# ScalarE and VectorE: two weight tiles split ahead of the rows at the start of an expert item

### Which function is being tuned?

```python
def swiglu_2(h, w_gate, w_up, w_down):
    return (jax.nn.silu(h @ w_gate) * (h @ w_up)) @ w_down

def moe_swiglu(h, router, w_gate, w_up, w_down):
    bsz, n, d = h.shape
    t = h.reshape(-1, d)
    logits = (t @ router).astype(jnp.float32)
    top_val, top_idx = lax.top_k(logits, TOP_K)
    top_w = jax.nn.softmax(top_val, axis=-1)
    combine = jnp.sum(jax.nn.one_hot(top_idx, N_EXPERTS, dtype=jnp.float32) * top_w[..., None], axis=1).astype(h.dtype)
    out = jnp.zeros_like(t)
    for e in range(N_EXPERTS):
        out = out + combine[:, e:e + 1] * swiglu_2(t, w_gate[e], w_up[e], w_down[e])
    return out.reshape(bsz, n, d)

def reference(...):
    x = first_block(...)
    return second_block(x, ...)
```

### Which lines change?

In an item ScalarE makes the high parts of tiles 5 and 6 before it splits the rows. VectorE still weighs the rows first, and then makes the low parts of tiles 5 and 6, where it made that of tile 5 alone, before it takes the rows' low part. Nothing is added or left out: all the operations are the same, in another order.

```diff
@@ ScalarE, item(i)
+                upto(AHEAD + 2)
                 split_rows()
                 for g in range(NG):
                     n = at[("gate", g, GROUPS[g] // 128 - 1)]
@@ VectorE, item(i)
                 dve.wait_ge(weight_used, MOE + i * FFU)
                 weigh_rows()
-                upto(SPLIT)
+                upto(AHEAD + 2)
                 split_rows()
                 for g in range(NG):
```

### What did one profiled run look like?

How to read it: one execution, slowest core, us unless ns; L and a number is a source line. 1 busy time by engine, 2 the same in 40 slices (tenths; PEclk the granted TensorE clock), 3 DMA queues, 4 the chain that set the end, 5 groups by cost and what they waited for, 6 DMA issues and landing times.

```text
span 3329.7 us, 51372 instructions
## 1 busy us (share of the span) xinstructions
PE 3096.6 (93%) x18975; PEld 2711.4 (81%) x18975; DVE 2234.6 (67%) x3157; ACT 1768.5 (53%) x2466; POOL 23.2 (1%) x46
## 2 busy tenths in 40 slices
PE   6999889899989999989999999889969999999996
PEld 5988778799878978987979878787958888888885
DVE  4665655566566666557566665566548988889885
ACT  4445533344544445355444453455347877777774
POOL 0000000000000000000000000000000000000000
PEclk9998999999999998999999999989979999999998
DMA  6853354786426755364578654434439999999995
GB/s 201 269 177 103 112 162 146 241 268 184 146 82 204 226 150 137 100 166 117 156 226 266 190 179 140 142 99 129 117 125 351 348 332 338 339 328 370 337 336 210
DMA packets 662299, 686.63 MB, mean 206 GB/s; under 512 B 22132, under 2 KB 517637, under 8 KB 660805
## 3 DMA queue, kind: packets, MB, share of 16 engines
q1 hardware_dynamic: 658512, 665.22, 62.4%
q0 software_dynamic: 3264, 18.55, 1.5%
q10 hardware_dynamic: 308, 0.09, 0.0%
HBM read 680.10 MB, written 3.67 MB: 205 GB/s over the span
## 4 chain that ended last, share of the span: by engine, by line
PE 81%; DVE 8%; ACT 5%; issue 3%; DMA 1%; DVEq 1%; ACTq 0%; SPq 0%; POOL 0%
PE W L615 30%; PE ACC L615 18%; PE W L698 13%; PE W L699 7%; PE W L608 5%; PE ACC L608 4%; DVE wlo L1601 2%; ACT whi L1196 2%; PE ACC L1005 1%; DVE TT L1627 1%; DVE R L1620 1%; DVE HB L1623 1%; PE ACC L1014 1%; DVE wlo L2019 1%; PE W L1023 1%
## 5 line engine op out<-in xcount | busy, mean ns | idle before, releaser
L1601 DVE TENSOR_TENSOR wlo<-raw,whi 128x1024 fp32r<-128x1024 f32 (+3 forms) x684 | 768.8, 1143 | 494.3 <-ACT whi L1196 492.7
L698 PE MATMUL W<-HB,whi 128*128 128x512 f32 x2112 | 763.9, 403 | 26.5 <-DVE HB L1623 15.7
L1196 ACT ACTIVATE whi<-raw 128x1024 fp32r<-128x1024 f32 (+3 forms) x684 | 657.8, 984 | 66.6 <-DMA raw<-in_ffn_w_in 36.3
L2019 DVE TENSOR_TENSOR wlo<-raw,whi 128x1024 fp32r<-128x1024 f32 x528 | 616.1, 1219 | 85.8 <-ACT whi L1480 79.9
L699 PE MATMUL W<-HB,wlo 128*128 128x256 f32 x2112 | 596.9, 283 | 0.0
L1480 ACT ACTIVATE whi<-raw 128x1024 fp32r<-128x1024 f32 x528 | 543.7, 1059 | 84.9 <-PE W L615 44.2
L615 PE MATMUL W<-HB,whi 128*128 128x256 f32 x2640 | 499.8, 291 | 22.1 <-DVE HB L1623 16.3
L698 PEld LDWEIGHTS W<-HB,whi 128*128 128x128 f32 x2112 | 401.3, 190 | 130.5 <-issue 19.0
L615 PE MATMUL W<-whi,HB 128*128 128x512 f32 (+1 forms) x1664 | 480.4, 374 | 18.6 <-DVE wlo L2019 15.3
L615 PEld LDWEIGHTS W<-HB,whi 128*128 128x128 f32 x2640 | 422.6, 197 | 32.8 <-issue 20.7
L699 PEld LDWEIGHTS W<-HB,wlo 128*128 128x128 f32 x2112 | 404.0, 191 | 0.0
(11 more groups left out here) (379 smaller groups left out, 4089.7 us busy)
## 6 DMA issues: line engine op xcount, KB each, us to landing
raw<-in_moe_w_gate SPq DMA_DIRECT2D x183, 512.0 KB, 5.1
raw<-in_moe_w_up SPq DMA_DIRECT2D x180, 512.0 KB, 5.4
raw<-in_ffn_w_in SPq DMA_DIRECT2D x176, 512.0 KB, 3.9
raw<-in_moe_w_down SPq DMA_DIRECT2D x176, 512.0 KB, 5.3
raw<-in_w_in SPq DMA_DIRECT2D x105, 512.0 KB, 4.0
raw<-in_ffn_w_out SPq DMA_DIRECT2D x88, 512.0 KB, 3.5
scratch<-in_w_mod SPq DMA_DIRECT2D x54, 512.0 KB, 7.0
raw<-in_mix_w_in SPq DMA_DIRECT2D x48, 512.0 KB, 3.8
```

The source lines that it names most:

```text
L698: mm(o, wh[:, w], HB[:, k, :], start=k == 0, stop=False, skip_group_check=True)
L1196: A_(whi[:, g % SPLIT, 0:LONG[g]], raw[:, g % RAW, 0:LONG[g]], ACT.Copy).then_inc(weight_high, 1)
L1601: V.tensor_tensor(wlo[:, g % RAW, 0:LONG[g]], raw[:, g % RAW, 0:LONG[g]], whi[:, g % SPLIT, 0:LONG[g]].bitcast(F32), ALU.subtract).then_in ...
L2019: V.tensor_tensor(wlo[:, g % RAW, :], raw[:, g % RAW, :], whi[:, g % SPLIT, :].bitcast(F32), ALU.subtract).then_inc(weight_split, 1)
```

### What were the times without the change?

| | |
|---|---|
| time, median of 3 runs | 3321.33 us (3318.5 to 3334.4) |
| the profiled execution's own time | 3331.47 us |
| span of its trace | 3329.7 us |
| TensorE matmul busy | 3096.6 us, 93% |
| VectorE busy | 2234.6 us, 67% |
| ScalarE busy | 1768.5 us, 53% |
| mean granted TensorE clock | 0.956 of full speed |
| `wlo` of the item stage, line 2019 | 528 operations, 1219 ns each |
| `whi` of the item stage, line 1480 | 528 operations, 1059 ns each |
| chain that ended last, PE share | 81% |

### What happened to the run time?

The kernel needs nearly the same time, 0.44% less.

The kernel after takes 3304.94 us, the kernel before 3318.47 us (medians of 22 runs of each); the ratio is 0.9956 with a 95% interval of [0.9941, 0.9972]. So the change saves 0.44%, some 14.6 us, with an interval of 9 to 20 us; the two medians differ by 13.5 us.

The account below looks back on a forecast made before the run. The prediction took TensorE to be the limit in the items, waiting only for low weight parts at starts. Seven savings of 2.15 us and one of 1.3 gave 16.4 us, 0.49%, so 3305 us, range 3300 to 3316.

Parts of the forecast that it names:

- What bounds the stage: In the items: TensorE is the limit and waits there only for low weight parts, 16 waits, 15.3 us.
- The loss at a start before: At each of 8 item starts: tile 5 1.55 us late, tile 6 0.91 more; with the refill about 2.5 us.
- The residue after: At an item start, tile 7 ready at 2691.0, wanted at 2690.82: 0.2 us late, with a refill some 0.35.
- The saving per start: At item starts: about 2.15 us saved at each of seven, 1.3 us at the first.
- The rows' low part: VectorE's low part of the rows at an item start, claimed to come still some 10 us before its use.
- The step that missed: Sum over the item starts: 7 times 2.15 and 1.3 give 16.4 us, 0.49%, as the kernel's saving.
- the way to a slower kernel: At eight starts, less weight-stream slack brings waits back, giving back 2.15 us and 1.5 more: 3333 us; over 0.5% slower 0.04.

### Why was the prediction right in its time and missed one cost?

The main cause of the gain is ScalarE's order. TensorE takes weight tiles in two parts, a high part that ScalarE makes and a low part that VectorE makes from it. Before, at each of eight item starts, ScalarE stood idle until VectorE had weighed the rows of the item that had ended, split those rows, and only then made the high part of weight tile 5, for which VectorE idled 2.10 us and TensorE in turn; TensorE lost 2.6 to 2.7 us at seven of the starts and 1.8 us at the first. With ScalarE taking two weight tiles first, and VectorE as before, the stage of the items fell from 811.98 to 797.52 us, as far as with the whole change (798.05 us). With VectorE's order alone, two tiles' low parts ahead of the rows', it fell by 1.7 us.

- **The time.** Foretold were 3305 us, in 3300 to 3316, 16.4 us or 0.49% less, with a chance of 0.51 for a change within 0.5% and 0.45 for more. Measured were 3304.94 us and a ratio of 0.9956 [0.9941, 0.9972]. That the two times agree so closely is luck. The forecast was taken off 3321.33 us, the median of 3 runs of the kernel before, and 22 runs of it gave 3318.47, 2.9 us less; the medians differ by 13.5 us, 2.9 less than the 16.4 foretold. The two misses cancel.
- **What bounds the stage.** It was said that TensorE is the limit and waits for nothing there but low parts at item starts. TensorE's busy time in the stage was 793.5 of 812.0 us before and 792.3 of 798.05 us after: nearly all the time saved is idle time. The transfers, which the forecast gave no part in the bound, were close behind: the DMA engines were busy 0.95 of the stage before and 0.96 after.
- **The loss at a start before**, estimated at 2.5 us from two late starts and a refill (the first tile behind a wait takes longer), measured 2.59. The listed waits, 2.0 us there, were less than the loss, since a wait is counted from the end of the last matmul, which overlaps the next by 0.16 us, and each refill adds 0.13 us.
- **The residue after.** With VectorE taking the rows third, tile 7 was foretold to be 0.2 us late, with the refill 0.35. It was late by 0.34, with the refill 0.47: VectorE went on 0.20 us behind its signal to ScalarE, where 0.08 had been put. The saving per start, foretold as 2.15 us at seven starts and 1.3 at the first, was 2.13 and 1.87, together 16.8 us for a foretold 16.4; no row stood behind the 1.3. The rows' low part, foretold some 10 us before its use, was done 8.2 us before it.
- **The step that missed.** The sum took the saving at the starts for the saving of the whole. The transfers were named only as the way to a slower kernel, and had no term in the sum. In the profiled execution they gave back 2.9 us: in four of eight items tiles 20 to 23 took 0.35 to 1.15 us longer, one of these items lost 0.40 us more ahead of them, and ScalarE waited 40.8 us on transfers where it had not waited before. With half of each weight tile loaded in both kernels these losses went, and the change was worth 16.6 us. So the forecast had the saving at the starts a little too small and left out the loss behind them.

By the timeline, the transfers had an unseen helper before the change. SyncE, which issues the loads, issues none for 6.3 to 7.6 us at each turn of its loop, in both kernels; as long as TensorE stood still for 2.6 us of about the same time, the buffers were not used up meanwhile. In the pause its queue shows nothing that it waits for, and what it executes there is short: a compare-and-branch of 53 ns, and some 0.8 us around the reading of the expert's number. The same reading in the middle of the loop's body pauses nothing: loads are issued 1.35 us apart across it. The rest of the pause is two gaps, 3.3 to 4.7 us behind the branch and 1.3 to 1.6 us behind the reading in the kernel after. In each of the two, at all seven turns of all six traces, the instruction queue moves one packet of 8 KB, and SyncE goes on 1.5 to 1.9 us after that packet starts. That fits a pause in which SyncE waits for its own instructions; no run takes them out of the way, so it is not shown. The Trainium skill, "Advanced Engine Details and Errata", section "ISA Cache", gives an engine's instruction cache as 32 KB in only two lines. No run here changes the length of SyncE's loop, so whether it outgrows that is not shown either.

### What carries over to other kernels?

Where two engines feed a third, look at the start of each stretch for the engine that waits for a by-product before it goes on with the feed: work whose result is wanted 8 us later can go behind work that is wanted in 2 us, and if the first engine of the chain keeps the old order, changing the second does little (1.7 us here, where the first engine's order brought 14.5). Read what a stall costs from the starts of the work, not from the list of waits alone. And before counting a removed stall as gained, look at what used it to catch up: here 2.9 of 16.8 us went back to late weight transfers, which by the timeline are paused at the same place and had 2 us less to recover. And set a forecast on the time of many runs: the median of 3 was 2.9 us above that of 22.

### What was not expected of the hardware?

The two profiled executions, of the kernel before and of the kernel after, differ by 9.3 us ahead of the items, in code that is the same. A stretch of attention work was 13 us shorter in the kernel after, and smaller differences the other way took some of that back. There the granted clock of TensorE was 0.50 in the kernel before, the lower of its two levels (1.2 GHz), and 0.96 in the kernel after, nearly the upper (2.4 GHz). Windows (us, busy time and instructions of PE, PEld, DVE, ACT and POOL, granted clock, DMA share, GB/s), before:

```profile
1300.00:1313.00 13.00, 7.79 (x21) 5.74 (x22) 10.01 (x16) 9.66 (x17) 0.54 (x1) 0.75 1.15 284
1313.00:1342.00 29.00, 29.00 (x113) 25.27 (x113) 13.68 (x55) 12.20 (x44) 0.00 (x0) 0.50 0.12 46
```

and after:

```profile
1300.00:1316.00 16.00, 9.93 (x39) 7.13 (x37) 10.94 (x16) 12.81 (x24) 0.54 (x1) 0.83 1.16 291
1316.00:1332.00 16.00, 16.00 (x113) 14.27 (x112) 14.08 (x55) 13.78 (x46) 0.00 (x0) 0.96 0.28 98
```

The 113 matmuls, the same but for one at an edge, took 29 us in one and 16 us in the other; ahead of them the engine had been about as busy, 7.79 of 13 and 9.93 of 16 us. A difference of spans between two profiles is therefore not the worth of a change; the stage that the change touches is.
